# Weight tiles of 4 MB in an expert layer, and a first gather in feature halves

## The edit

Five things change. The up weights of a block become two tiles of 4 MB, and the down weights one tile of 4 MB, in which a partition holds 32 KB that are contiguous in HBM instead of 16 KB. Blocks 0 to 2 and the last load them in halves of 2 MB, the others whole. One up tile is now the shared one (index 0) and is used last in a block; the other has a buffer for each parity. The features go to the partitions in another order, so the transposes of the activations become 16 matmuls with 64 columns. The first gather is done in two feature halves in two banks, evicted separately, its first tile between the second token tile's logits, and the router's transposed tokens have room for one token tile, which moves some first loads of block 1 forward.

```diff
-        UT, DT = KT // 2, KT // 4
-        SHARED = UT - 2
-        ORDER = (SHARED, *range(SHARED), SHARED + 1)
-        ORDER_0 = tuple(range(UT))
-        ORDER_LAST = (*range(SHARED, UT), *range(SHARED))
-        up_w = [[at(16 * j, 2, 2, D) for j in range(UT)] for _ in range(2)]
-        up_w[1][SHARED:] = [at(kb, 2, 2, D) for kb in (104, 160)]
-        dn_w = [[at(kb, 4, D) for kb in (64, 80)], [at(kb, 4, D) for kb in (176, 120)]]
+        UT, STEPS = 2, 4
+        up_w = [[at(0, 4, 2, D), at(32, 4, 2, D)], [at(0, 4, 2, D), at(160, 4, 2, D)]]
+        dn_w = [at(64, KT, D), at(104, KT, D)]
...
-        hT = at(176, KT, TOK)
+        hT = at(152, KT, P)
...
-            def load_up_tile(b, e, parity, j):
+            def load_up(e, parity, j):
                 sp.dma_start(up_w[parity][j],
-                             w_up[bass.ds(e, 1), 2 * P * j:2 * P * (j + 1), :]
-                             .rearrange("o (p r) (h n) -> p (o r) h n", r=2, h=2)).then_inc(up_in[parity][j], 16)
+                             w_up[bass.ds(e, 1), 4 * P * j:4 * P * (j + 1), :]
+                             .rearrange("o (p r) (h n) -> p (o r) h n", r=4, h=2)).then_inc(up_in[parity][j][0], 16)
+            def load_up_half(e, parity, j, half):
+                sp.dma_start(up_w[parity][j][:, 2 * half:2 * half + 2],
+                             w_up[bass.ds(e, 1), 4 * P * j:4 * P * (j + 1), :]
+                             .rearrange("o (p q r) (h n) -> q p (o r) h n", q=2, r=2, h=2)[half])\
+                    .then_inc(up_in[parity][j][half], 16)
+            def load_dn(e, parity):
+                sp.dma_start(dn_w[parity], w_dn[bass.ds(e, 1), :, :].rearrange("o (p r) n -> p (o r) n", p=P))\
+                    .then_inc(dn_in[parity][0], 16)
...
             sp.wait_ge(s["mixed"], 4)
-            load_up_tile(1, 1, 1, SHARED + 1)
+            load_up_half(1, 1, 1, 0)
+            load_up_half(1, 1, 1, 1)
             sp.wait_ge(s["out_ps"], 3)
...
-            load_dn(1, 1, 1, 1)
+            load_dn_half(1, 1, 1)
             sp.wait_ge(s["out_ps"], 4)
-            load_up_tile(1, 1, 1, SHARED)
-            sp.wait_ge(s["lg_ps"], 2)
-            load_dn(1, 1, 1, 0)
-            def load_up(b, e, parity, order=ORDER):
-                for k in range(SHARED):
-                    sp.wait_ge(s["up_used"], UT * b - UT + order.index(k) + 1)
-                    load_up_tile(b, e, parity, k)
+            load_dn_half(1, 1, 0)
+            def load_shared(b, e, parity):
+                sp.wait_ge(s["up_used"], STEPS * b)
+                load_up(e, parity, 0)
             def load_ahead(b, e, parity):
-                sp.wait_ge(s["up_used"], UT * b - UT)
-                for k in range(SHARED, UT):
-                    load_up_tile(b, e, parity, k)
-            def load_downs(b, e, parity):
-                for j in range(DT):
-                    sp.wait_ge(s["dn_used"], DT * b - 2 * DT + j + 1)
-                    load_dn(b, e, parity, j)
+                sp.wait_ge(s["up_used"], STEPS * (b - 2) + 2)
+                load_up(e, parity, 1)
+            def load_down(b, e, parity):
+                sp.wait_ge(s["dn_used"], 2 * b - 2)
+                load_dn(e, parity)
...
-            for k in range(1, SHARED):
-                sp.wait_ge(s["up_used"], k + 1)
-                load_up_tile(1, 1, 1, k)
-            for j in range(SHARED, UT):
-                sp.wait_ge(s["up_used"], j + 1)
-                load_up_tile(2, 2, 0, j)
-            load_downs(2, 2, 0)
+            sp.wait_ge(s["up_used"], 2)
+            load_up_half(1, 1, 0, 1)
+            for half in range(2):
+                sp.wait_ge(s["up_used"], 3 + half)
+                load_up_half(2, 0, 1, half)
+            for half in range(2):
+                sp.wait_ge(s["dn_used"], half + 1)
+                load_dn_half(2, 0, half)
+            for half in range(2):
+                sp.wait_ge(s["up_used"], STEPS + 3 + half)
+                load_up_half(2, 0, 0, half)
+            load_ahead(3, 3, 1)
+            load_down(3, 3, 1)
+            load_shared(3, 3, 1)
+            load_ahead(4, 4, 0)
+            load_down(4, 4, 0)
...
-            with sp.Fori(2, TURN, 2) as b:
+            with sp.Fori(4, TURN, 2) as b:
...
-                load_up(b, this, 0)
+                load_shared(b, this, 0)
                 load_ahead(b + 1, after, 1)
-                load_downs(b + 1, after, 1)
-                load_up(b + 1, after_up, 1)
+                load_down(b + 1, after, 1)
+                load_shared(b + 1, after_up, 1)
                 load_ahead(b + 2, later, 0)
-                load_downs(b + 2, later, 0)
+                load_down(b + 2, later, 0)
...
             logits(1, 0)
             turn_h(1, 1)
-            up_bias(0)
+            gather_first(0, 0)
             logits(1, 1)
-            gather_first(0)
+            gather_first(0, 1)
+            up_bias(0, (0,))
             ranks(1)
+            up_bias(0, (1,))
...
-                transposes([(B[3][:, P * j:P * j + P], act_s[:, P * j:P * j + P]) for j in range(4)])\
-                    .then_inc(s["aT2_ps"], 1)
+                for k in range(KT):
+                    for h in range(2):
+                        rows = slice(64 * h, 64 * h + 64)
+                        last = pe.matmul(B[3][rows, 64 * k:64 * k + 64], act_s[:, 64 * k:64 * k + 64], ident[:, rows],
+                                         start=(k == 0), stop=True, skip_group_check=True)
+                last.then_inc(s["aT2_ps"], 1)
...
-            gathered(1)
+            for n in range(2):
+                dve.wait_ge(s["xg_ps"], n + 1)
+                TTo(xg[:, 4 * n:4 * n + 4], B[2 + n][:, 0:4 * SLOTS].rearrange("p (j c) -> p j c", j=4),
+                    g2_rows[:, 4 * n:4 * n + 4].unsqueeze(2).to_broadcast([P, 4, SLOTS]), ALU.mult)\
+                    .then_inc(s["xg"], 1)
```

More of the change, by code:

```diff
@@ L222, in mixer_and_experts @@
         sig_t = at(140, 4 * P)
-        actT = at(142, 4, 2, SLOTS)
+        actT = at(142, KT, SLOTS)
         y_s = at(144, 4 * P)
@@ L232, in mixer_and_experts @@
         gw_k = at(148, TT, E, TOPK)
[L233 to L237, removed]
-        rank = at(149, TT, E)
[L239 to L245, removed]
+        lg = at(202.75, TT, E)
+        top_v = at(203, TT, 8)
+        top_f = at(203.125, TT, 8)
+        top_w = at(203.25, TT, 8)
+        gw = at(203.5, TT, 2, E)
+        rank = at(149, TT, E)
+        cnt = at(204, E)
+        ovf = at(204.125, E)
+        ovt = at(204.25, E)
+        cum = at(204.375, E)
+        before = at(204.5, E)
+        tabf = at(204.625, 16)
+        gwT = at(148, TOK)
         h_junk = at(198, 512)
@@ L257, in mixer_and_experts @@
         slot_in = [ctx.enter_context(nc.semaphore(f"slot{i}_in")) for i in range(RING)]
-        up_in = [[ctx.enter_context(nc.semaphore(f"up{i}_in")) for i in range(UT)]] * 2
-        up_in[1] = up_in[0][:SHARED] + [ctx.enter_context(nc.semaphore(f"up{i}_in_odd")) for i in range(SHARED, UT)]
-        dn_in = [[ctx.enter_context(nc.semaphore(f"dn{i}_in_{parity}")) for i in range(DT)]
+        up_in = [[[ctx.enter_context(nc.semaphore(f"up{j}_in_{parity}_{half}")) for half in "ab"]
+                  for j in range(1 if parity == "odd" else 0, UT)] for parity in ("even", "odd")]
+        up_in[1].insert(0, up_in[0][0])
+        dn_in = [[ctx.enter_context(nc.semaphore(f"dn_in_{parity}_{half}")) for half in "ab"]
                  for parity in ("even", "odd")]
@@ L316, in _, with load_dn_half @@
         def _(sp):
-            def load_up_tile(b, e, parity, j):
+            def load_up(e, parity, j):
                 sp.dma_start(up_w[parity][j],
-                             w_up[bass.ds(e, 1), 2 * P * j:2 * P * (j + 1), :]
-                             .rearrange("o (p r) (h n) -> p (o r) h n", r=2, h=2)).then_inc(up_in[parity][j], 16)
[L323 to L327, removed]
+                             w_up[bass.ds(e, 1), 4 * P * j:4 * P * (j + 1), :]
[8 more added lines that the diff above has]
+                    .then_inc(dn_in[parity][0], 16)
+            def load_dn_half(e, parity, half):
+                sp.dma_start(dn_w[parity][:, 4 * half:4 * half + 4],
+                             w_dn[bass.ds(e, 1), :, :].rearrange("o (p q r) n -> q p (o r) n", q=2, r=4)[half])\
+                    .then_inc(dn_in[parity][half], 16)
             for t in range(TT):
@@ L464, in _ @@
                 after_up = expert_of(b + 1)
-                load_up(b, this, 1)
-                load_downs(b, this, 1)
+                load_shared(b, this, 1)
+                load_down(b, this, 1)
                 load_ahead(b + 1, after, 0)
-                load_up(b + 1, after_up, 0)
-                load_downs(b + 1, after, 0)
+                load_shared(b + 1, after_up, 0)
+                load_down(b + 1, after, 0)
                 load_ahead(b + 2, later, 1)
             last = expert_of(last_b)
-            load_up(last_b, last, 1)
```

(86 more changed lines are left out.)

30 lines of the change are left out of this document (15 added, 15 removed).

## The program it belongs to

```python
def reference(x, ...):
    ...
    h = h + mixed @ w_out[l]
    hn = rms_norm(h, norm2_g[l])
    h = h + moe_ffn(hn, w_router[l], b_router[l], w_up[l], b_up[l], w_down[l], b_down[l])

def moe_ffn(hn, w_router, b_router, w_up, b_up, w_down, b_down):
    logits = (xf @ w_router + b_router).astype(jnp.float32)
    top_v, top_i = lax.top_k(logits, TOP_K)
    top_w = jax.nn.softmax(top_v, axis=-1)
    ...
    def expert_block(args):
        xb, e = args
        hup = xb @ w_up[e] + b_up[e]          # 1024 -> 2048
        glu = jnp.minimum(hup[:, 0::2], SWIGLU_LIMIT)
        lin = jnp.clip(hup[:, 1::2], -SWIGLU_LIMIT, SWIGLU_LIMIT)
        act = glu * jax.nn.sigmoid(SWIGLU_ALPHA * glu) * (lin + 1.0)
        return act @ w_down[e] + b_down[e]    # 1024 -> 1024
    ...
    out = jnp.zeros_like(xf).at[row_tok].add(ys * row_w[:, None].astype(ys.dtype))
```

## The kernel as it stood

| what | before |
|---|---|
| median of 3 runs | 1155.17 us (1155.09 to 1155.34) |
| profiled execution, its time | 1155.1 us |
| profiled execution, span of the profile | 1153.3 us |
| PE busy | 1100.5 us, 95% of the span |
| DVE, ACT busy | 298.4 us, 165.4 us |
| DMA | 435.07 MB, mean 377 GB/s, 62710 packets |
| chain that ended last | PE 48%, DMA 43%, DVE 6% |

### Profiler output for the unedited kernel

One profiled execution on the slowest core, in us unless ns is written; L12 is line 12 of the kernel. 1 busy time (PEld: TensorE's weight loads), 2 busy tenths in 40 slices (PEclk: granted clock), 3 DMA queues, 4 the chain that ended last, 5 costly groups with the idle time before them and its releaser, 6 DMA issues.

```text
span 1153.3 us, 14336 instructions
## 1 busy us (share of the span) xinstructions
PE 1100.5 (95%) x5286; PEld 447.4 (39%) x5286; DVE 298.4 (26%) x801; ACT 165.4 (14%) x339; POOL 34.1 (3%) x51
## 2 busy tenths in 40 slices
PE   7999999999999999999999999999999999999997
PEld 4468877543333333333333333333333333333332
DVE  5987244141121111111111111111111111111111
ACT  3043440111111111111111111111111111111110
POOL 5120010000000000000000000000000000000000
PEclk9999999999999999999999999999999999999999
DMA  7743587899999999999999999999999999999995
GB/s 219 197 130 76 147 265 282 355 360 399 430 428 428 428 428 428 430 429 428 428 428 428 428 429 427 430 428 428 428 428 428 429 428 430 428 428 427 428 429 232
DMA packets 62710, 435.07 MB, mean 377 GB/s; under 512 B 19760, under 2 KB 28000, under 8 KB 37984
## 3 DMA queue, kind: packets, MB, share of 16 engines
q1 hardware_dynamic: 56912, 433.17, 91.8%
q0 software_dynamic: 608, 1.34, 0.5%
q10 hardware_dynamic: 5168, 0.27, 0.3%
HBM read 432.01 MB, written 1.57 MB: 376 GB/s over the span
## 4 chain that ended last, share of the span: by engine, by line
PE 48%; DMA 43%; DVE 6%; SPq 2%; issue 1%; ACT 1%; DVEq 0%; ACTq 0%
DMA arena<-in_w_up 42%; PE bank L975 22%; PE bank L1013 8%; PE bank L640 2%; PE bank L886 2%; PE bank L941 2%; PE bank L586 2%; PE bank L926 2%; SPq L348 2%; DMA arena<-in_w_in 1%; PE bank L813 1%; PE bank L825 1%; PE bank L842 1%; PE bank L602 1%; PE bank L772 1%
## 5 line engine op out<-in xcount | busy, mean ns | idle before, releaser
L975 PE MATMUL bank<-arena 128*64 128x512 f32 x2048 | 455.0, 596 | 33.8 <-DMA arena<-in_w_up 33.0
L975 PEld LDWEIGHTS bank<-arena 128*64 128x64 f32 x2048 | 144.0, 137 | 338.1 <-issue 271.4
L1013 PE MATMUL bank<-arena 128*64 128x512 f32 x1024 | 226.8, 595 | 0.7 <-ACT arena L1250 0.7
L1678 DVE TENSOR_SCALAR arena<-bank 128x256 f32<-128x256 f32 x64 | 27.2, 425 | 509.7 <-PE bank L975 509.7
L1013 PEld LDWEIGHTS bank<-arena 128*64 128x64 f32 x1024 | 70.7, 137 | 134.0 <-issue 133.1
L1243 ACT ACTIVATE arena<-arena 128x256 f32<-128x256 f32 x64 | 26.6, 417 | 461.9 <-DVE arena L1679 461.9
L586 PEld LDWEIGHTS bank<-arena 128*128 128x128 f32 x446 | 48.7, 143 | 87.8 <-issue 83.4
L586 PE MATMUL bank<-arena 128*128 128x128 f32 x446 | 74.4, 290 | 7.8 <-DMA arena<-in_x 4.7
L941 PE MATMUL bank<-arena 64*128 64x512 f32 x256 | 63.6, 615 | 0.7 <-ACT arena L1253 0.7
L926 PE MATMUL bank<-arena 128*64 128x512 f32 x248 | 60.1, 605 | 0.0
L602 PE MATMUL bank<-arena 128*128 128x512 f32 x128 | 57.2, 607 | 1.2 <-DMA arena<-in_w_in 1.2
(11 more groups left out here) (283 smaller groups left out, 505.4 us busy)
## 6 DMA issues: line engine op xcount, KB each, us to landing
arena<-in_w_up SPq DMA_DIRECT2D x127, 2048.0 KB, 25.5
arena<-in_w_down SPq DMA_DIRECT2D x64, 2048.0 KB, 26.9
arena<-in_w_in SPq DMA_DIRECT2D x16, 1024.0 KB, 5.7
arena<-in_w_out SPq DMA_DIRECT2D x4, 1024.0 KB, 6.4
arena<-in_w_proj_ssm SPq DMA_DIRECT2D x8, 256.0 KB, 6.6
arena<-in_w_proj_att SPq DMA_DIRECT2D x2, 1024.0 KB, 8.7
arena<-in_w_up SPq DMA_DIRECT2D x2, 1024.0 KB, 5.7
arena<-in_x SPq DMA_DIRECT2D x2, 512.0 KB, 4.5
```

The source lines that it names most:

```text
L975: last = pe.matmul(B[n][64 * h:64 * h + 64, :], xg[:, 2 * j + r, :], up_w[parity][j][:, r, h, 512 * n:512 * n + 512], start=False, stop=(j ...
L1013: last = pe.matmul(B[3][64 * n:64 * n + 64, :], actT[:, k % 4, k // 4, :], dn_w[parity][k // 4][:, k % 4, 512 * n:512 * n + 512], start=(k ...
L1678: TS(part(glu_t, n), v[:, 0], LIMIT, None, ALU.min)
```

## Forecast, written ahead of the run

Weight transfers were taken to set the pace from about 300 us to the end. The sum was 1155.2 - 8.5 - 0.8 + 4 + 1 = about 1151 us, range 1143 to 1161 us.

## Timing with the edit

Slower: a run takes 0.60% more time than it did.

The kernel became slower: 1163.31 us (median of 5, 1160.56 to 1164.06) against 1155.34 us for the kernel before beside it (1155.09 to 1156.44). The ratio over all runs is 1.0060, its 95% interval 1.0046 to 1.0074; the two medians alone stand at 1.0069. The kernel is 7 to 8 us slower, 0.6 to 0.7%.

A forecast was written before the change was run, and what follows sets the result against it.

The forecast's parts named there:

- The step that failed: Ahead of block 0: first gather in halves lets first up matmuls follow the 2.10 us gather without 0.78 us wait, minus 0.8 us.
- The term of the larger packets: Weight transfers from block 3 on: 32 KB packets save up to 2%, 16 us; half counted, minus 8 to 9 us.
- The straight line through two packet sizes: Weight transfers: a line through 97 ns for 2 KB and 612 ns for 16 KB leaves some 24 ns per packet.
- The idle time from later requests: Block 1's shared weights requested after the third step, not the second; with a smaller gap before block 3, plus 4 us.
- The small matmuls: 16 small matmuls replace four activation transposes (0.63 us); waits hide them except in the last two blocks, plus 1 us.
- The price of 0.13 us: Activations' small matmuls: 2.10/16 = 0.13 us each, so 16 cost up to 2.1 us, about 1 us if pairs overlap.
- the slower way to about 1160 us: Packet size does nothing at 428 GB/s, or small matmuls use up PE's waits; losses stand alone. Chance of slower: 0.38.

## Looking back

### Why the prediction was wrong

About 1151 us was forecast (1143 to 1161 us), a gain from larger packets over smaller losses. It took 1163.31 us, 8 us more than before and beyond the forecast range.

**The main cause.** To give every partition 32 KB in a row, the change deals the features to the partitions in fours, and so the first gather reads its stationary operand 16 bytes apart instead of 8. One load of 128x128 weights then takes 327 ns instead of 197 ns. Three stretches of such loads stand on TensorE between the last tokens' transposes and block 0, the first now ahead of the last logits, the second ahead of the bias and the ranks. Block 0 started at 244.01 instead of 237.66 us and gave its first piece of buffer back at 247.74 instead of 241.01 us. By then all buffers were full: from 236 to 250 us the DMA share was 0.12 instead of 0.99, some 12 us idle in a kernel whose end the transfers set. Part of that idle time is only moved, since the buffers also filled earlier; what counts is the moment when the first buffer is given back. It came 6.7 us later, and from there to the end it took 914.1 us before and 915.6 us after. With block 0 alone put back into the old order of features, and all else as changed, the kernel took 1153.52 us: the slow loads cost 9.8 us, with the fall of the clock that went with them, more than the whole loss of 8 us.

**The step that failed.** The prediction said that the first gather in halves saves 0.8 us, since the first up matmuls no longer wait 0.78 us for the eviction after a gather of 2.10 us. The wait did go. But the gather of 2.10 us was carried over as if the change left it alone, and it became 4.00 us, the one ahead of it 1.98 and 2.00 us for its halves instead of 2.02 us for the whole; the new order of features was costed in the activations' transposes only. The diff shows it in the slice of the first gather: `r=4` and `[:, k]` on an operand that TensorE loads as weights. A smaller step was left at nothing too: the bias, one group of 1.09 us before, is split into two that take 1.07 us each at full clock. Even with the fast loads back, the 0.8 us mostly did not come: from the last transposes to block 0 it took 8.2 us, against 8.4 us before.

**What made it dear.** The clock fell to half from about 235 to 249 us. Against the kernel with block 0 in the old order, whose clock stayed at 1.00, the two halves of the bias took 1.70 and 1.97 us instead of 1.07 us each, and the first up matmuls (32 records) 9.60 instead of 7.09 us. The first buffer was given back 8.0 us later, and the two traces show where that comes from: 0.4 us lies ahead of the last transposes, 3.7 us in the three stretches of the gather, 2.2 us in bias and ranks, 1.7 us in the first up matmuls. Bias, ranks and up matmuls read their weights as before, so these 3.9 us are the clock's; of the 3.7 us, 1.9 us lie in the last stretch of the gather, which at half clock took 3.65 us in another run with the old order too.

Slow loads and the fall of the clock went together: in each of 25 runs of four kernels with the new order in block 0 the mean granted clock was 0.997 or less; with the old order behind the new placing it was 0.999 or more in 19 of 26. But in the other 7 the clock fell with fast loads, and in 28 of 36 runs of the kernel before, for some 4 us around 240 us in its profile; what brings it down was not isolated. In the kernel before, where the gather stood behind the logits, the new order alone cost 2.7 us; in the changed kernel with the gather back at that place and the bias in one piece it took 1159.45 us, so place and bias account for 3.9 of the 9.8 us. With fast loads a fall of the clock cost about 3 us.

**The term of the larger packets, minus 8 to 9 us: right in kind, too large.** The rate rose from 428 to 431 GB/s, 0.7% of some 790 us, or 5.5 us (the rates are rounded: 4 to 7 us). With the old order of features, 4 MB loads against halves of 2 MB gave 5.4 us at equal clock by the medians and 4.4 us by the means; with the new order, the time from the first buffer given back to the end was 2.4 us longer with halves. Whether the size of the packets or the smaller number of loads does it was not separated. The straight line through two packet sizes promised 2%. The Trainium skill, page "DMA: Bandwidth & Descriptors", section "Where 436 GB/s comes from", puts the ports' ceiling at 435.2 GB/s. An estimate from that figure leaves at most 1.7% over 428 GB/s; the highest stretch of 200 us here, 433 GB/s, stays below the ceiling, and no run shows the ceiling itself.

**The idle time from later requests, plus 4 us: about right.** The gaps at 280 to 290 and 310 to 320 us are 3.5 and 1.6 us long; the kernel before had 1.6 us between 260 and 300 us. The cause fits too: with block 0 in the old order the gaps were 4.8 and 1.2 us, and moving two requests forward shrank both to 0.4 us. But it opened one of 2.4 us further on, and the time fell by only 1.2 us, within the noise.

**The small matmuls, plus 1 us: about right, with luck.** They took 1.15 us in the last block against 0.63 us, and the last block as a whole 0.6 us more. The price of 0.13 us was 2.10 us divided by 16, but the 16 are records, two to a matmul; by that price 16 small matmuls would cost 4.2 us. That they took 1.15 us for 32 records, 0.04 us each, the prediction could not read from its rows. TensorE still waited 26.7 us for weights, so they did not become the limit, and the rate did rise; these were the two conditions of the slower way to about 1160 us. The time did land on that side, but by a way that the prediction did not name.

**The sum as measured.** Idle DMA time from 236 to 250 us, 12.2 us more; from 210 to 230 us, where the earlier requests filled a gap, 2.6 us less (share 1.00 against 0.87); 260 to 300 us, 2.0 us more; 310 to 320 us, 1.4 us more; the higher rate, 5.5 us less. That is 7.5 us of the 8.3 us by which the span grew; the stretches not counted between 160 and 236 us add 0.2 us. Without the slow loads the terms as measured (5.5 us less, 0.2 us less, 3.4 to 4.4 us more, 0.6 us more) come to 1153.5 to 1154.5 us, and the kernel with block 0 in the old order took 1153.52 us. The other terms together were thus 2 to 3 us off the forecast 1151 us, with some luck in the clock, which stayed up in all ten runs of that kernel.

### What to carry to other kernels

When a layout is changed for the sake of transfers, cost every reader of the data again: an operand that was read at full speed every 8 bytes took 1.7 times as long every 16 bytes, at a place where nothing hid it. In a kernel bound by its transfers, look for the moment when all buffers are full and the first is given back; here each microsecond that the work ahead of it grew was close to a microsecond of the end (with the first buffer given back between 239.75 and 247.74 us in four kernels with the same loads, the time from there to the end varied by 2.3 us). A layout that only the steady state needs can be left out of the first block: here that alone turned 8 us lost into 2.5 us gained, most of which is the clock, as the next section says.

### What the runs showed that was not expected

The weight loads of the new order take 327 ns at full clock, and the third gather, at half clock, took 4.00 us for 16 records, the same 0.25 us each as at full clock. The old order at half clock took 3.65 us in one run (the one with two requests moved forward) against 2.10 us at full clock. At half clock, then, the stride costs some 0.4 us of 4.0 us, at full clock 1.9 us, and an average over both states would hide it.

The fall of the clock in the stretch ahead of block 0 comes and goes between executions of one kernel: the old order with all loads in halves had it in 5 of 10 runs, at about 3 us a time. The kernel before had a mean clock of 0.999 or more in 8 of its 36 runs beside the experiments, with a median of 1154.3 us; at equal clock the change with block 0 in the old order (1153.52 us) is only 0.8 us faster than before, which lies within the spread of either. Most of its 2.5 us is the clock.
